# Sample state updates with contraction over 32 rows and values spread over four blocks

**Profile.** How to read it: one execution, slowest core, us unless ns; L and a number is a source line. 1 busy time by engine, 2 the same in 40 slices (tenths; PEclk the granted TensorE clock), 3 DMA queues, 4 the chain that set the end, 5 groups by cost and what they waited for, 6 DMA issues and landing times.

```text
span 2147.7 us, 25540 instructions
## 1 busy us (share of the span) xinstructions
PE 1948.7 (91%) x10368; PEld 1595.5 (74%) x10368; DVE 1473.7 (69%) x1824; ACT 1122.1 (52%) x1156; POOL 12.6 (1%) x27
## 2 busy tenths in 40 slices
PE   5997778799997988788699999999999999999995
PEld 3894566699996873766577878778787877878883
DVE  3843755645436834747578878888888887878884
ACT  4741323432325732333366767676676766767673
POOL 0000000000000000000000000000000000000000
PEclk9996898899998997889699999999999999999998
DMA  9343523343352436233278989989898998989990
GB/s 369 137 166 127 223 85 136 118 142 141 110 178 101 141 128 252 94 123 118 78 302 332 354 323 357 336 331 351 325 361 326 342 344 329 356 316 356 341 336 26
DMA packets 70618, 505.32 MB, mean 235 GB/s; under 512 B 8064, under 2 KB 8224, under 8 KB 11872
## 3 DMA queue, kind: packets, MB, share of 16 engines
q1 hardware_dynamic: 68112, 488.29, 60.6%
q0 software_dynamic: 2384, 15.34, 2.0%
HBM read 494.88 MB, written 8.72 MB: 234 GB/s over the span
## 4 chain that ended last, share of the span: by engine, by line
issue 53%; PE 31%; DVE 10%; ACT 3%; DMA 1%; SPq 0%; DVEq 0%; POOL 0%; ACTq 0%; POOLq 0%
PE bank L573 31%; DMA raw<-in_ada 1%; ACT L1133 1%; ACT work L1133 1%; DVE work L1529 1%; DVE wlo L399 1%; DVE work L1750 1%; DVE work L1681 1%; ACT hh L1133 0%; DVE work L1621 0%; DVE work L1530 0%; DMA work<-in_s_gla 0%; ACT hT L1133 0%; DVE hl L1462 0%; DVE hT L1478 0%
## 5 line engine op out<-in xcount | busy, mean ns | idle before, releaser
L399 DVE TENSOR_TENSOR wlo<-raw,whi 128x2048 fp32r<-128x2048 f32 (+1 forms) x412 | 919.9, 2262 | 206.7 <-ACT whi L394 205.4
L394 ACT ACTIVATE whi<-raw 128x2048 fp32r<-128x2048 f32 (+1 forms) x412 | 761.3, 1889 | 74.1 <-PE bank L573 73.5
L1133 ACT ACTIVATE work<-bank 128x512 f32<-128x512 f32 (+6 forms) x295 | 134.5, 473 | 478.8 <-PE bank L573 405.9
L573 PE MATMUL bank<-whi,hg_high 128*128 128x512 f32 x896 | 369.1, 412 | 1.5 <-DVE hg_low L1900 1.5
L573 PE MATMUL bank<-wlo,hg_high 128*128 128x512 f32 x896 | 355.0, 396 | 0.0
L573 PE MATMUL bank<-whi,hg_low 128*128 128x512 f32 x896 | 354.9, 396 | 0.0
L573 PE MATMUL bank<-hh,whi 128*128 128x320 f32 x944 | 299.7, 317 | 46.0 <-DVE hl L1462 38.0
L573 PE MATMUL bank<-hh,wlo 128*128 128x320 f32 x944 | 293.5, 311 | 0.0
L573 PE MATMUL bank<-hl,whi 128*128 128x320 f32 x944 | 293.4, 311 | 0.0
L573 PE MATMUL bank<-work 128*128 128x128 f32 (+13 forms) x1552 | 256.8, 326 | 38.0 <-ACT work L1133 11.7
L573 PEld LDWEIGHTS bank<-work 128*128 128x128 f32 (+4 forms) x1552 | 192.1, 199 | 88.7 <-issue 33.2
(11 more groups left out here) (235 smaller groups left out, 1658.2 us busy)
## 6 DMA issues: line engine op xcount, KB each, us to landing
raw<-in_moe SPq DMA_DIRECT2D x336, 1024.0 KB, 4.8
raw<-in_ada SPq DMA_DIRECT2D x56, 1024.0 KB, 9.0
raw<-in_w_in SPq DMA_DIRECT2D x30, 1024.0 KB, 4.8
raw<-in_gu SPq DMA_DIRECT2D x22, 1024.0 KB, 4.8
raw<-in_down SPq DMA_DIRECT2D x16, 704.0 KB, 4.0
raw<-in_w_out SPq DMA_DIRECT2D x8, 1024.0 KB, 9.8
work<-in_s_gdn POOLq DMA_DIRECT2D x2, 2048.0 KB, 9.5
out_gdn_s<-work POOLq DMA_DIRECT2D x2, 2048.0 KB, 7.4
```

The costliest lines, as they stand in the source:

```text
L394: ac.activation(whi[:, part(n), 0:width(n)], raw[:, n % SLOTS, 0:width(n)], ACT.Copy).then_inc(S("w_high"), 1)
L399: ve.tensor_tensor(wlo[:, n % SLOTS, 0:width(n)], raw[:, n % SLOTS, 0:width(n)], whi[:, part(n), 0:width(n)], ALU.subtract).then_inc(S("w_ ...
L573: return pe.matmul(out, lhsT, rhs, start=start, stop=stop, **k)
L1133: return ac.activation(out, in_, func, **k)
```

**Timings so far.**

| what | value |
|---|---|
| time, median of 3 runs | 2151.07 us (2148.55 to 2151.28) |
| profiled execution, its own time | 2149.45 us |
| profiled execution, span | 2147.7 us |
| TensorE (PE) busy | 1948.7 us, 91% |
| VectorE (DVE) busy | 1473.7 us, 69% |
| ScalarE (ACT) busy | 1122.1 us, 52% |
| granted TensorE clock, mean | 0.941 |
| DMA, mean over the span | 235 GB/s |

**Task.**

```python
def step(s, inp):
    qd, kd, vv, bl = inp
    o = jnp.einsum('bthk,bhkv->bthv', qd, s)
    s = s * jnp.exp(bl)[..., None] + jnp.einsum('bthk,bthv->bhkv', kd, vv)
    return s, o
```

**Change tried.** The values are masked to four blocks instead of eight: the copy `s` holds the rows of sequence `s` and of sequence `s + 4` (`seq4`). Rows 0 to 31 of it hold sequences 0 to 3, rows 32 to 63 sequences 4 to 7. Each of the two products of a head now runs over its own 32 rows of keys and values, and streams all 512 columns. The buffer of the GLA values shrinks from 1024 to 512 columns, and what lies behind it moves down.

```diff
-N_CF = _pack(CF, [..., ("seq", NSEQ), ("block", TS)])
+N_CF = _pack(CF, [..., ("seq", NSEQ), ("block", TS), ("seq4", NSEQ // 2)])
...
+    put(f, CF, "seq4", np.arange(TS)[:, None] // LSEQ % 4 == np.arange(4)[None, :])
...
-        GVM = v3(take(1024), NSEQ)
+        GVM = v3(take(512), 4)
...
                             for c in range(2):
-                                ins = mm(B[6 + c][lo:lo + 64, :], GKDT[0:TS, p * P + lo:p * P + lo + 64],
-                                         GVM[0:TS, 4 * c:4 * c + 4, :])
+                                rows = slice(32 * c, 32 * c + 32)
+                                ins = mm(B[6 + c][lo:lo + 64, :], GKDT[rows, p * P + lo:p * P + lo + 64], GVM[rows, :, :])
...
                     for c in range(2):
-                        ins = mm(SBANK[h % 2][c][:, :], DSET[0][2][0:TS, h * P:(h + 1) * P], vm[0:TS, 512 * c:512 * c + 512])
+                        rows = slice(32 * c, 32 * c + 32)
+                        ins = mm(SBANK[h % 2][c][:, :], DSET[0][2][rows, h * P:(h + 1) * P], vm[rows, 0:512])
...
-                            do(tt(GVM[0:TS, :, :], mid(GVT[0:TS, h * P:(h + 1) * P], NSEQ), last(cst("seq", TS), GV), ALU.mult), "gla_vm")
+                            do(tt(GVM[0:TS, :, :], mid(GVT[0:TS, h * P:(h + 1) * P], 4), last(cst("seq4", TS), GV), ALU.mult), "gla_vm")
...
-                    vm = v3((D01, D34)[h % 2], NSEQ)
-                    go(tt(vm[0:TS, :, :], mid(DY[0:TS, h * P:(h + 1) * P], NSEQ), last(cst("seq", TS), NK), ALU.mult), "dvm")
+                    vm = v3((D01, D34)[h % 2][:, 0:512], 4)
+                    go(tt(vm[0:TS, :, :], mid(DY[0:TS, h * P:(h + 1) * P], 4), last(cst("seq4", TS), NK), ALU.mult), "dvm")
```

More of the change, by code:

```diff
@@ L124 @@
 CF = {}
-N_CF = _pack(CF, [("ident", P), ("ones", P), ("tri", P), ("tri_s", TS), ("strict", P), ("seq", NSEQ), ("block", TS)])
+N_CF = _pack(CF, [("ident", P), ("ones", P), ("tri", P), ("tri_s", TS), ("strict", P), ("seq", NSEQ), ("block", TS), ("seq4", NSEQ // 2)])
 CB = {}
```

**Estimate beforehand.** TensorE was taken as the bound where the change acts. 13.8 us from 16 pairs and 1.8 us from narrower masking made 15.6 us, less about one for surfacing waits: 2136.5 us, range 2131 to 2147 us.

**Outcome.** Run time stayed within half a per cent, down by 0.49%.

| what | before | with the change |
|---|---|---|
| time, median of 6 runs each | 2150.89 us | 2138.92 us |
| ratio of the times, 95% interval | | 0.9951 (0.9941 to 0.9962) |
| profiled execution, its own time | 2149.45 us | 2140.56 us |
| profiled execution, span | 2147.7 us | 2138.8 us |
| PE busy | 1948.7 us | 1939.0 us |

The account below looks back on a forecast made before the run.

Parts of the forecast that it names:

- The mechanism: In GLA and GDN updates, a pair's two products, on rows 0 to 31 and 32 to 63 and into two banks, run simultaneously.
- waits that surface once TensorE is faster: An allowance of about one microsecond taken off the summed gain of 15.6 us.
- nothing should be given back in the expert stage: The expert stage starts earlier by the same time as the gain, so it gives nothing back.
- A pair saves 0.86 us.: In GLA and GDN updates, a pair of products costs two passes instead of four, 0.86 us less.
- VectorE's narrower masks save 1.8 us where TensorE waits for them.: Masking takes about 0.61 us for 1.22; about 0.6 us in GLA and 0.30 in GDN show, 1.8 us over two layers.
- All 16 pairs lie on the path.: 4 heads, 2 parts (GLA and GDN) and 2 layers make 16 pairs, all on the path: 13.8 us.

**Why the prediction was right, and where its sum was too large.**

The prediction was 2136.5 us (2131 to 2147), from a gain of 15.6 us less one. Measured were 2138.92 us and a gain of 10.5 us (8.2 to 12.7). The mechanism holds, and two terms of the sum were too small. (A GLA stage is counted here from the landing of its states to the last step of the norm of the heads.) One is the allowance of one microsecond for "waits that surface once TensorE is faster": in the two traces the four updates of the GLA part ended 4.06 and 2.43 us sooner, for the 4.0 us a layer of the sum, and their stages 0.92 and 2.20 us sooner, so that about 5 us went there and not one. The other is the sentence that nothing should be given back in the expert stage, which gave back 1.3 us.

The main cause of the gain is that the two products of a pair, on different rows of the array and into different banks, run at the same time. A pair takes 1.07 us instead of 1.93 us. With both products put on the same 32 rows, and all else as in the change, it takes 1.93 us again and the kernel's time is 1.0015 (1.0001 to 1.0029) of the time before: no gain is left. The Trainium skill says in "TensorEngine Tiling (Array Packing)", Tiling Modes, Key Properties, that different tiles of the array can load weights and multiply in parallel. The traces agree, with 0.86 us saved per pair.

**A pair saves 0.86 us.** Right to a hundredth, in both forms (1.93 to 1.07 us and 1.98 to 1.13 us).

**VectorE's narrower masks save 1.8 us where TensorE waits for them.** Near: the masking takes 0.68 us, not 0.61. With the masks narrowed but both products of a pair on the same rows, the updates of the GLA part end 0.5 and 0.3 us sooner in the two layers, and the output projection that holds the GDN updates is 0.4 us shorter in each, 1.7 us in all.

**All 16 pairs lie on the path.** Right for the 8 of the GDN part: the stretch from the norm of the heads to the next weights fell from 41.44 to 37.65 us in layer 0 and by the same 3.79 us in layer 1, with 3.74 predicted. For the 8 of the GLA part it is true at the updates themselves in layer 0, but not at the end of their stage. There the last addition to the states ends 4.06 us sooner, counted from their landing, and the stage 0.92 us sooner. In between TensorE takes up the next four loads of modulation weights, 4 MB, and these are issued as soon as it has used up the four before. That happens between the first and second update, so the issue moved by 1.2 us only (15.55 to 14.36 us after the states have landed), while the products that need the data moved by 4.3 us. They stop after 6 of 32 passes until a load has landed. With those loads halved the stage is 34.95 us long instead of 38.27, its 4 us are kept, and the same cut in the kernel before brings nothing (ratio 1.0004, 0.9995 to 1.0013).

The stop is not the whole price. From its start to its end this group of 32 passes takes 5.77 us before and 9.17 us with the change, 3.4 us more, and TensorE idles for 0.75 us of that. The passes also ran at a lower clock. These windows cover the 32 passes of the kernel before, the last 26 with the change, and the 32 with the change and halved loads (columns: window, its length, busy time of PE, PEld, DVE, ACT and POOL, granted clock, DMA share, GB/s):

```profile
214.16:219.93 5.77, 5.76 (x33) 1.32 (x33) 3.09 (x5) 1.86 (x3) 0.00 (x0) 0.62 1.02 429
```

```profile
212.85:219.34 6.49, 6.49 (x27) 1.41 (x27) 2.43 (x4) 0.00 (x0) 0.00 (x0) 0.55 1.02 427
```

```profile
211.43:217.26 5.83, 5.83 (x33) 1.37 (x33) 3.09 (x5) 1.86 (x3) 0.00 (x0) 0.62 1.02 427
```

The granted clock rose from 0.5 to 1.0 at 218.5 us before and at 218.7 us with the change, 4.3 and 8.5 us after the group had begun, and 4.5 us after it with the loads halved. The first 6 passes of the change ran at 0.50 as well. Whether the stop itself delayed the rise was not separated from the wait.

**In layer 1 the clock took the larger part of the loss, in the one trace of the change.** The last addition came only 2.43 us sooner there, and the stage closed 2.20 us sooner. The granted clock has to rise from 0.5 (1.2 GHz) to 1.0 (2.4 GHz) during the updates. Windows of half a microsecond around that moment, before and then with the change and with the same columns, show it:

```profile
825.50:826.00 0.50, 0.50 (x8) 0.00 (x0) 0.00 (x0) 0.00 (x0) 0.00 (x0) 0.50 0.00 0
826.00:826.50 0.50, 0.50 (x9) 0.01 (x1) 0.00 (x0) 0.00 (x0) 0.00 (x0) 0.92 0.00 0
```

```profile
825.50:826.00 0.50, 0.50 (x8) 0.00 (x0) 0.00 (x0) 0.00 (x0) 0.00 (x0) 0.50 1.00 410
826.00:826.50 0.50, 0.50 (x4) 0.00 (x0) 0.00 (x0) 0.00 (x0) 0.00 (x0) 0.77 1.01 426
```

It rose at 826.1 and 826.2 us of the two spans, although the stage had begun 3.9 us earlier with the change. So 19 us of the stage instead of 15 ran at the lower rate: the second pair took 1.97 us there for 1.07 us at the full clock, and the two modulation steps behind it 3.44 us for 1.92 us. That late rise is the exception: in the other seven traces of this case the clock rose 15.1 to 15.6 us after the states of layer 1 had landed, and in all eight 14.1 to 16.1 us after those of layer 0. With the change in the GLA part alone it rose 15.1 us into layer 1's stage, the updates got their 4 us, and the wait for the loads with the slower products behind it took 3.9 of them. With the change and the loads of layer 0 halved it rose 15.4 us into it, the updates ended 3.9 us sooner, and the stage closed 2.6 us sooner. So the loads held four of the five GLA stages that had the change and full loads, and the clock one; how often the clock does it is not known from one trace of each kernel. The Trainium skill, in "TensorE: Matmul & The Clock Gate", What's actually happening, says that the chip's look at TensorE's activity doesn't start anew with a kernel, so that the moment of the rise varies. The sixteen stages agree that it varies, and don't show the reason.

**Nothing is given back in the expert stage.** Wrong by 1.3 us. The stage's products have no line in the change, but the table of constants grew by 4 columns and everything behind it moved by 16 bytes. With only these columns added, the kernel before takes 1100.17 us from the router's first numbers to the end instead of 1098.87 us. On average a product there starts 0.3 ns later after the one before it.

The ledger of the two traces: 7.6 us in the GDN part, 0.9 and 2.2 us in the two GLA stages, less 1.35 us in the expert stage, is 9.3 us, and the spans differ by 8.9 us, as the changed run also began its first products 0.3 us later. The parts timed alone agree: the change in the GDN part gained 5.2 us (3.2 to 7.1), in the GLA part 3.4 us (1.5 to 5.6), and each has paid the 1.3 us of the expert stage. With these paid once, the two together give 9.9 us for the 10.5 us of the whole change.

**What to carry to other kernels.**

A pair of products with short contractions is worth placing on different rows of the array. Here the two also went into different banks, and one bank for both was not tried. Check that it happens by the length of the pair in the timeline, and by a copy of the kernel that puts both on the same rows. When a stretch on the path gets shorter, ask for each load behind it what event lets it be issued: if that event lies at the beginning of the stretch, the load hardly moves and becomes the next bound. And compare stages that the change doesn't touch, as a table that grows by a few columns can move every buffer behind it.

**What the hardware showed that was not expected.**

- Four more columns in a table, by which all later buffers lie 16 bytes further on, lengthened the step from one product of the expert stage to the next from 981.58 us / 4,319 = 227.3 ns to 982.85 us / 4,319 = 227.6 ns on average, in all six kernels that had them. About 3,900 of these products have 512 columns, the others fewer. Which of the operands pays wasn't separated.
- The granted clock rose 14.1 to 16.1 us after the landing of the states in fifteen GLA stages of the eight traces, and 19.2 us after it in the sixteenth, layer 1 of the changed kernel. What set that one apart is open.
- A pair of float32 products with 512 columns on 32 rows each, both on the same rows, takes 1.93 us, just as with 64 rows: here the number of rows alone changed nothing.
